# Two heads at once in the second attention: scores and V products in halves of the array, weight parts in four landing places, the output product by token halves

### Which function is being tuned?

```python
B_GROUPS = ((128, 1), (512, 4), (2048, 16)); B_HEADS = 16; B_HEAD_DIM = 64
proj = (x @ w_in).reshape(bsz, seq, len(B_GROUPS), 3, B_HEADS, B_HEAD_DIM)
for g, (window, dil) in enumerate(B_GROUPS):
    o, l = dilated_group(proj[:, :, g, 0], proj[:, :, g, 1], proj[:, :, g, 2], rel_bias, window, dil)
...
wts = jax.nn.softmax(jnp.stack(lses, axis=2), axis=2)
o = jnp.einsum('bsgh,bsghe->bshe', wts.astype(x.dtype), jnp.stack(outs, axis=2))
return o.reshape(bsz, seq, B_HEADS * B_HEAD_DIM) @ w_o
```

### Which lines change?

Attention b gets a function of its own, `attention_b_phase`.

- **Scores**: `logits(n, a)` now computes both heads' scores, for query half a (a = 0: 128 queries by 128 keys, a = 1: 128 by 256). Matmuls of head 0 (array rows 0 to 63) and of head 1 (rows 64 to 127) alternate, by a list written out. The softmax steps go by query half for both heads.
- **V products**: `pv(j, g)` does both heads of group g, alternating between the halves of the array's columns. `trans(j, g)` transposes both heads.
- **Order**: the attention work of pair j lies in smaller lots between the pieces of pair j+1.
- **Weight parts** land in four places in turn instead of three fixed ones.
- **The first pair's splits**: GpSimd does none. Parts 0 and 2 are split at the end of experts m0, part 1's upper half in n1 and its lower half in attention b. The fourth part (first of pair 1) is loaded at the end of m0 too.
- **The output product** is split by token halves: the first half of each unit (`out_part(u, 0)`) stands between the last pair's attention steps, the second halves come at the end.
- **Loops in line**: the loops of attention a, attention b and the experts' refills are written out.

```diff
--- before.py
+++ after.py
@@ -172,11 +172,7 @@
 
             def loop(eng, stage):
 
-                stage(0, 0, 0)
-                with eng.Fori(0, STEPS // 2 - 2) as it:
-                    stage(2 * it + 1, 1, it)
-                    stage(2 * it + 2, 0, it + 1)
-                for j in range(STEPS - 3, STEPS):
+                for j in range(STEPS):
                     stage(j, j % 2, j // 2)
 
             def split(eng, part, table, at, j, b, half):
@@ -379,6 +375,325 @@
...
+            S = ar("scores", [P, 2, G, LINE])
+            pT = ar("pT", [P, 2, 2, LINE])
...
+            def score_at(c, a):
+                if a == 0:
+                    return 512 * (2 if c == 0 else 4)
+                return 512 * 2 if c == 0 else 512 * 3 + 256
...
+                            sp.wait_ge(pr_done, PP * ((q - 4) // 3) + USED[(q - 4) % 3])
+                            load_part(sp, j, i)
+                            if i == 1 and j >= 2:
+                                sp.wait_ge(stt_done, 4 * j - 4)
+                                load_bias(sp, j, j % 2)
...
+                    def logits(n, a):
+                        pe.wait_ge(pr_free, PP * n + 6)
+                        wait(pe, stt_done, 4 * n + 2 * a)
+                        if a == 0:
+                            turns = ((0, 2, 1), (1, 0, 0), (1, 1, 0), (0, 0, 0), (1, 2, 0), (0, 1, 0), (0, 2, 0))
+                        else:
+                            turns = ((0, 0, 1), (1, 1, 1), (0, 1, 1), (1, 2, 1), (1, 0, 1))
+                        final = {max(k for k, turn in enumerate(turns) if turn[0] == c) for c in range(2)}
+                        for k, (c, g, qa) in enumerate(turns):
+                            width = P * (qa + 1)
+                            at = score_at(c, qa) + g * width
+                            last = pe.matmul(flat[:, at:at + width], qk[rows(c), 0, g, qa * P:qa * P + P], qk[rows(c), 1, g, 0:width],
+                                             start=True, stop=True)
+                            if k in final:
+                                last.then_inc(qk_done, 1)
+
+                    def trans(j, g):
+                        pe.wait_ge(nrm, 4 * j + 4)
+                        for c in range(2):
+                            w = 6 * j + 2 * g + c
+                            wait(pe, pt_ev, w - 1)
+                            for s in range(3):
+                                last = pe.transpose(psum[:, 5 + c, s * P:s * P + P], prob[:, c, g, s * P:s * P + P], ident[:, :])
+                            last.then_inc(tr_done, 1)
+
+                    def pv(j, g):
+                        pe.wait_ge(pt_ev, 6 * j + 2 * g + 2)
+                        if g == 0:
+                            wait(pe, ot_ev, j)
+                        for s, (lo, hi) in enumerate(((0, SEQ), (P, SEQ))):
+                            for c in range(2):
+                                at = g * P + c * B_HD
+                                last = pe.matmul(psum[rows(c), 7, lo:hi], vb[:, j % 2, s, at:at + B_HD],
+                                                 pT[:, c, (3 * j + g) % 2, 256 * s:256 * s + hi - lo],
+                                                 start=(g == 0 and s == 0), stop=(g == G - 1 and s == 1), skip_group_check=True)
+                                if s == 1:
+                                    last.then_inc(pv_done, 1)
+
+                    def out_part(u, a):
+                        if a == 0:
+                            pe.wait_ge(oT_lower, u + 1)
+                            pe.wait_ge(wo_lower, u + 1)
+                        for step, (x, w) in enumerate(((oT_up, wo_up), (oT_low, wo_up), (oT_up, wo_low))):
+                            for cc in range(2):
+                                for n in range(2):
+                                    pe.matmul(psum[:, 2 * a + n, :], x[:, 2 * u + cc, a * P:a * P + P],
+                                              w[:, u, cc, n * 512:n * 512 + 512], start=(u == 0 and step == 0 and cc == 0),
+                                              stop=(u == UNITS - 1 and step == 2 and cc == 1))
+
+                    for i in range(7):
+                        piece(0, i)
+                    logits(0, 0)
+                    piece(0, 7)
+                    logits(0, 1)
+                    for j in range(PAIRS - 1):
+                        n = j + 1
+                        for i in range(3):
+                            piece(n, i)
+                        trans(j, 0)
+                        piece(n, 3)
+                        trans(j, 1)
+                        pv(j, 0)
+                        piece(n, 4)
+                        trans(j, 2)
+                        pv(j, 1)
+                        piece(n, 5)
+                        pv(j, 2)
+                        piece(n, 6)
+                        logits(n, 0)
+                        piece(n, 7)
+                        logits(n, 1)
+                    j = PAIRS - 1
+                    pe.wait_ge(pr_free, PP * PAIRS)
+                    out_part(0, 0)
+                    trans(j, 0)
+                    out_part(1, 0)
+                    trans(j, 1)
+                    pv(j, 0)
+                    out_part(2, 0)
+                    trans(j, 2)
+                    pv(j, 1)
+                    pv(j, 2)
+                    out_part(3, 0)
+                    pe.wait_ge(stt_done, 4 * PAIRS)
+                    for u in range(UNITS):
+                        out_part(u, 1)
...
+                    def pT_out(j, g):
+                        for c in range(2):
+                            act.wait_ge(tr_done, 6 * j + 2 * g + c + 1)
+                            wait(act, pv_done, 2 * (3 * j + g - 1))
+                            act.activation(pT[:, c, (3 * j + g) % 2, :], psum[:, 5 + c, 0:LINE], ACT.Copy).then_inc(pt_ev, 1)
...
+                    for i in range(4):
+                        evac(0, i)
+                    split(1, 0)
+                    evac(0, 4)
+                    evac(0, 5)
+                    split(1, 1)
+                    evac(0, 6)
+                    exps(0, 0)
+                    for j in range(PAIRS - 1):
+                        n = j + 1
+                        evac(j, 7)
+                        split(n, 2)
+                        evac(n, 0)
+                        exps(j, 1)
+                        evac(n, 1)
+                        evac(n, 2)
+                        pT_out(j, 0)
+                        evac(n, 3)
+                        pT_out(j, 1)
+                        split(n + 1, 0)
+                        evac(n, 4)
+                        pT_out(j, 2)
+                        evac(n, 5)
+                        o_out(j)
+                        split(n + 1, 1)
+                        evac(n, 6)
+                        exps(n, 0)
+                    j = PAIRS - 1
+                    evac(j, 7)
+                    out_upper(0)
+                    exps(j, 1)
+                    out_upper(1)
+                    pT_out(j, 0)
+                    pT_out(j, 1)
+                    out_upper(2)
+                    pT_out(j, 2)
+                    o_out(j)
+                    out_upper(3)
...
+                    def chain(j, a):
+                        if a == 0:
+                            dve.wait_ge(bias_in[j % 2], 64 * (j // 2) + 64)
+                        dve.wait_ge(qk_done, 4 * j + 2 * a + 2)
+                        wait(dve, ex_done, 4 * j)
+                        for c in range(2):
+                            at = score_at(c, a)
+                            src = flat[:, at:at + G * P * (a + 1)].rearrange("p (g n) -> p g n", g=G)
+                            dve.scalar_tensor_tensor(out=S[:, c, :, keys(a)], in0=src, scalar=scale,
+                                                     in1=bias_b[:, j % 2, c, :, ::-1][:, :, keys(a)], op0=ALU.mult,
+                                                     op1=ALU.add).then_inc(stt_done, 1)
+                        for c in range(2):
+                            dve.wait_ge(stt_done, 4 * j + 2 * a + c + 1)
+                            dve.tensor_reduce(smax[:, c, a:a + 1], S[:, c, :, keys(a)], AX.XY, ALU.max).then_inc(red_done, 1)
+                        dve.wait_ge(red_done, 4 * j + 2 * a + 2)
+                        dve.tensor_scalar(nmax[:, :, a:a + 1], smax[:, :, a:a + 1], -1.0, None, ALU.mult).then_inc(max_done, 1)
...
+                    split(0, 1)
+                    split(1, 0)
+                    chain(0, 0)
+                    split(1, 1)
+                    for j in range(PAIRS - 1):
+                        chain(j, 1)
+                        normalise(j, 0)
+                        normalise(j, 1)
+                        split(j + 1, 2)
+                        split(j + 2, 0)
+                        chain(j + 1, 0)
+                        split(j + 2, 1)
+                    j = PAIRS - 1
+                    chain(j, 1)
+                    normalise(j, 0)
```

(37 more changed lines are left out.)

219 lines of the change are left out of this document (151 added, 68 removed).

### What did one profiled run look like?

How to read it: one execution, slowest core, us unless ns; L and a number is a source line. 1 busy time by engine, 2 the same in 40 slices (tenths; PEclk the granted TensorE clock), 3 DMA queues, 4 the chain that set the end, 5 groups by cost and what they waited for, 6 DMA issues and landing times. The chain is left out here.

```text
span 1692.0 us, 22126 instructions
## 1 busy us (share of the span) xinstructions
PE 1568.7 (93%) x8780; PEld 981.5 (58%) x8780; DVE 521.5 (31%) x845; ACT 449.6 (27%) x861; POOL 29.4 (2%) x23
## 2 busy tenths in 40 slices
PE   8888799999999999967899999879999999999995
PEld 6776674444544544526888889666454444444442
DVE  3644531211211211134545445353121111111113
ACT  3354221211211111122444454331112112112111
POOL 0110000000000000011000000000000000000000
PEclk8998989999999999987999999979999999999998
DMA  5345388999999999925656655346999999999981
GB/s 216 141 164 192 140 327 328 391 415 394 409 399 409 403 396 409 396 111 111 231 149 172 149 152 144 149 159 252 374 389 407 404 398 406 403 406 400 404 329 51
DMA packets 85607, 494.05 MB, mean 292 GB/s; under 512 B 9003, under 2 KB 25963, under 8 KB 30988
## 3 DMA queue, kind: packets, MB, share of 16 engines
q1 hardware_dynamic: 85516, 492.74, 76.2%
HBM read 491.56 MB, written 1.15 MB: 291 GB/s over the span
## 5 line engine op out<-in xcount | busy, mean ns | idle before, releaser
L954 PE MATMUL psum<-ring,m_X 128*64 128x512 f32 x2048 | 466.6, 597 | 9.0 <-issue 9.0
L954 PEld LDWEIGHTS psum<-ring,m_X 128*64 128x64 f32 x2048 | 142.7, 137 | 233.0 <-issue 225.5
L975 PE MATMUL psum<-ring,m_s_s_hid 128*64 128x512 f32 x1024 | 230.7, 592 | 0.9 <-ACT m_s_s_hid L806 0.9
L862 DVE SCALAR_TENSOR_TENSOR m_s_s_act<-m_s_s_sig,m_s_slot_gate,psum 128x256 f32<-128x256 f32 x64 | 30.7, 480 | 496.9 <-ACT m_s_s_sig L798 496.9
L975 PEld LDWEIGHTS psum<-ring,m_s_s_hid 128*64 128x64 f32 x1024 | 73.2, 137 | 146.6 <-issue 145.2
L870 DVE TENSOR_TENSOR m_s_y_lo<-psum,m_s_y_hi 128x512 fp32r<-128x512 f32 x128 | 88.6, 692 | 163.0 <-ACT m_s_y_hi L812 163.0
L812 ACT ACTIVATE m_s_y_hi<-psum 128x512 fp32r<-128x512 f32 x128 | 76.5, 597 | 156.7 <-PE psum L975 156.7
L928 PE MATMUL psum<-m_s_pick,xh 128*128 128x256 f32 x512 | 105.0, 286 | 6.6 <-DVE m_s_pick L852 6.6
L983 PE MATMUL psum<-m_s_y_hi,m_s_pickT 128*128 128x512 f32 x256 | 108.1, 422 | 1.8 <-DVE m_s_y_lo L870 1.8
L928 PE MATMUL psum<-m_s_pick,xl 128*128 128x256 f32 x512 | 103.4, 284 | 0.0
L983 PE MATMUL psum<-m_s_y_lo,m_s_pickT 128*128 128x512 f32 x256 | 100.8, 394 | 0.0
(11 more groups left out here) (250 smaller groups left out, 1800.4 us busy)
## 6 DMA issues: line engine op xcount, KB each, us to landing
ring<-in_moe_w_gate SPq DMA_DIRECT2D x128, 1024.0 KB, 12.1
ring<-in_moe_w_up SPq DMA_DIRECT2D x128, 1024.0 KB, 14.2
ring<-in_moe_w_down SPq DMA_DIRECT2D x128, 1024.0 KB, 8.4
raw<-in_b_w_in_parts SPq DMA_DIRECT2D x24, 1536.0 KB, 6.5
raw<-in_a_w_q SPq DMA_DIRECT2D x8, 1024.0 KB, 5.2
a_wo<-in_a_w_o SPq DMA_DIRECT2D x8, 1024.0 KB, 7.3
b_bias<-bias_lines SPq DMA_DIRECT2D x16, 384.0 KB, 9.6
b_wo<-in_b_w_o SPq DMA_DIRECT2D x4, 1024.0 KB, 13.5
```

What stands on the lines that cost most here:

```text
L862: dve.scalar_tensor_tensor(out=av[:, :], in0=sig[:, :], scalar=gsl[:, p.b:p.b + 1], in1=psum[:, 4 + p.b, D_EXPERT:], op0=ALU.mult, op1=ALU ...
L954: last = pe.matmul(psum[half(x), 4 + p.b, :].rearrange("p (i f) -> p i f", i=2), X[:, p.qb, k, 2 * p.b + x, :], ring[:, at:at + 2, k * D_E ...
L975: last = pe.matmul(psum[half(x), 6 + m, :], hid[:, j, half(x)], down_weights(p.slot, x, j, m), start=(j == 0), stop=(j == 1))
```

### How long did it take before?

| | us |
|---|---|
| time, median of 3 runs (lowest to highest) | 1698.1 (1696.49 to 1700.57) |
| the profiled execution, its own time | 1693.78 |
| its span, first to last instruction | 1692.0 |
| TensorE busy in the span | 1568.7 (93%) |
| VectorE, ScalarE, GpSimd busy | 521.5, 449.6, 29.4 |
| mean granted TensorE clock | 0.962 of 2.4 GHz |
| busy share of the DMA queue q1 | 76.2% of 16 engines' span |

### Faster or slower?

Run time went down by 2.2%.

The changed kernel takes 1661.9 us (median of 4 runs, 1658.96 to 1662.75) against 1699.3 of the kernel before in the same runs (1696.49 to 1702.83): a ratio of 0.9776, 95% interval 0.9752 to 0.9799. The forecast was 1664. The profiled execution has a span of 1657.3 us against 1692.0, 34.7 less, at the same mean granted clock, 0.962.

What follows compares the result with a forecast made beforehand. TensorE, busy 263.7 of 268.0 us, was taken to bound the seven pairs. -10.5 - 31.5 - 5.5 + 13.5 = -34.0 from 1693.8 gives 1659.8; the median being 4.3 more, 1664, range 1652 to 1682.

Steps and rivals of the forecast that it cites:

- n1, -10.5: Norm n1: without GpSimd's splits, two VectorE instructions that stood still for GpSimd get shorter, 4.2 + 6.3 = 10.5 us.
- Splits in m0 at nothing: Last two pairs of experts m0: the splits moved there from n1 cost nothing, hidden by TensorE's work.
- Pairs, -4.5 each: Seven pairs of attention b: scores 1.7, V products 2.3, waits 0.65, less 0.2 for changes; -31.5 in all.
- 2.3 when alternating: V products in each pair: both heads take 4.6 us now and 2.3 when alternating column halves, a gain of 2.3.
- Softmax, 0.8 us to spare: Each pair: VectorE's division ends at 7.8 us, TensorE has pieces until 8.6, so the softmax keeps up.
- The start, -5.5: Attention b, first piece to last scores: 5.5 us gained beyond the seven pairs, from the 4.42 stall and slow matmuls behind it.
- The end, +13.5: Attention b after the last scores: 37.8 us becomes 51.3, with three TensorE idle stretches and 0.9 us slow clock each.
- Loops at 0: Loops written in line: no TensorE wait stands at a loop's end, so 0 us.
- Row halves: Rival for the scores in each pair: row halves do not overlap, 13.6 us more, 1677.7; chance 0.08.
- The load of part 2 in each pair: Rival: this load is late for ScalarE's split; at 21 us each pair stalls 6.6, time 1710, slower; chance 0.05.

Runs made afterwards that it cites:

- the run with the steps apart: Changed kernel, with upper-by-upper products waiting only for upper parts and TensorE, ScalarE and VectorE reordered at attention b's end: 1638.2 us, 0.9657.

### Why the prediction came out close, point by point

- *n1, -10.5*: measured -10.5. The two waits went by what they cost, and putting GpSimd's splits back brought 7.5 us again.
- *Splits in m0 at nothing*: held. Their upper halves take 2.76 us each, and TensorE's last 2400 matmul records of m0 take 453.2 to 453.3 us in the profiles of all 14 kernels, with these splits or without.
- *Pairs, -4.5 each*: measured 4.6, from other parts. Scores gave 1.5 (4.3 to 2.8) where I said 1.7. Transposes, V products and their waits gave 3.4 (7.9 to 4.5, the latter 0.58 + 1.55 + 1.55 + 0.80), where I said 2.3 + 0.65: V products 2.1, the two waits 0.66, and the transposes, which I had left alone, 0.67, as their bursts are fewer and longer. The pieces cost 0.3 more, put down to the more frequent changes of kind, where I said 0.2. **What was wrong is the mechanism in "2.3 when alternating".** Halves do overlap, and two times over, but alternation is not what brings it: heads one behind the other, two matmuls each, cost the same. What counts is that nothing for the whole array stands between the heads. By the Trainium skill (TensorE: Matmul & The Clock Gate, Measured speedup vs the span model), from its figure for three tiles, two tiles would be worth an estimated 1.6 times; the lots show 2.0.
- *Softmax, 0.8 us to spare*: 1.23.
- *The start, -5.5*: measured -4.2. The load was there 30.9 us after the first piece (I said 29.3). TensorE had come to its wait after 30.0 us, not 31.2, so the stall was 4.04 and not 1.4. Behind it the pair lost 1.8 more where I had put 2: 1.4 in the first 4.4 us, at a granted clock of 0.63 (803.58 to 807.95), the rest mostly ahead of the first transposes. That is 5.8 for 3.4. The size also changes from one execution to the next: in eight kernels with this start, the first period is longer than the others by 1.1 to 8.4 us. So one profile does not size this term to a microsecond.
- *The end, +13.5*: measured +13.4, by luck: three errors cancel. The idle stretches were 7.65, 4.56 and 5.24 (8.3, 5 and 5.5), 1.3 less. I charged 0.9 us of slow clock to each; the lots behind them took 5.1, 4.5 and 5.3 us where 2.9 is the full-speed time, so 6.2 in all and not 2.7. And the work itself is 27.5 us at full speed (33.7 busy less 6.2), not the 29.7 I added up; the transposes and V products among the lots were given too much. The term most mis-sized is the slow clock. I had counted only the first group of matmuls behind each wait, and the slow stretch goes on behind it. In the trace before, the piece behind the slow scores took 4.6 us too (814.30 to 818.86) where it takes 2.9, so that wait cost 3.2 us in all; the transposes and V products behind the 4.34 us took 5.1 for 3.6. Counted so, a wait costs 1.5 to 3.2 us, and the 6.2 for three lies in that.

```profile
814.30 2.07 PE L1404 MATMUL psum<-xTh,b_w_hi 128*128 128x256 f32 x8
816.17 1.89 PE L1404 MATMUL psum<-xTl,b_w_hi 128*128 128x256 f32 x8
817.88 1.14 PE L1404 MATMUL psum<-xTh,raw_low 128*128 128x256 f32 x8
818.86 1.11 PE L1404 MATMUL psum<-xTh,b_w_hi 128*128 128x256 f32 x8
```

- *Loops at 0*: no difference in the measurement, for the loops over pairs of heads.
- *Elsewhere, not in the sum*: +2.3 ahead of m0's end and -3.6 behind n2. Eleven kernels of this study with the same code up to m0's end reach it between 748.2 and 752.9 us, the two with the old code at 747.9 and 748.4; since the last 453 us agree in all, the difference arises before them. Twelve kernels whose code behind attention b is the same take 565.7 to 571.2 us for it, against 569.7 in the kernel before. The granted clock there is 0.78 before and 0.88 after, in the 38 us from TensorE's first matmul of n2 on (1132.3 and 1101.2). So the -3.6 lies in the scatter between executions; the +2.3 is no larger than that scatter, but one profile of each kernel cannot say that none of it comes from the code. Why the clock differs is open.

The sum of -34.0 came within 1 us of the profile's -34.7. That is better than its terms deserve: n1 and the period were sized well, the start and the end had errors of 1 to 3.5 us inside them that fell against each other.

Of the rivals, none happened. Row halves do overlap. The load of part 2 in each pair, the one that could have made the kernel slower, is issued at 927.16 and used at 939.96, 12.8 us later; it is late for ScalarE by 1.47 us, and TensorE does not feel it.

### What carries over to other kernels?

Work for different halves of the array overlaps when nothing for the whole array stands between; put the two lots together; within two matmuls of each half their order does not matter. When a product has several terms, let each wait for its own operands only, and keep work at hand that waits for nothing: here idle stretches of 4.6 to 7.7 us cost themselves and a third as much again in slow clock. When a load is late, look at what keeps the queues busy ahead of it, not only at its own place: moving one load past another here moved the wait to the next, until the load of many small packets went behind both.

### What did the runs show of the hardware that was not expected?

- TensorE runs matmuls of one half of the array ahead of program order, past up to four records of the other half (937.15 and 914.42 us above).
- The bias loads take far more of the DMA engines' time than their bytes. In the run with the output weights moved, this is the row of attention b's first 30 us:

```profile
769.00:799.00 30.00, 30.00 (x213) 29.28 (x213) 11.05 (x8) 11.09 (x15) 0.00 (x0) 0.91 0.86 158
```

  The engines are busy 0.86 of the time and move 158 GB/s; among the experts, from 300 to 700 us, they are busy 0.99 of the time and move some 400. Of the 0.86, packets under 2 KB, which are the bias loads', make 0.64 and carry half of the bytes; those of the weights, of 8 KB and more, make 0.22 and carry the other half. Part 2, issued behind four of these loads at 788.1, was used at 805.05, 17 us later. With the bias loads behind it, the same stretch has 0.88 and 175 GB/s, little better: what changed is which load has to wait.
- After 7.65, 4.56 and 5.24 us of idle time the next lot of TensorE ran at a mean granted clock of 0.52, 0.62 and 0.50 and lost 2.2, 1.6 and 2.4 us. In the run with the steps apart, the idle stretch was 1.45 us and the granted clock stayed at 1.00, its upper level of 2.4 GHz.
